# A causal mask moved from GpSimd behind the exponential to TensorE ahead of it

**Trace summary.** How to read it: one execution, slowest core, us unless ns; L and a number is a source line. 1 busy time by engine, 2 the same in 40 slices (tenths; PEclk the granted TensorE clock), 3 DMA queues, 4 the chain that set the end, 5 groups by cost and what they waited for, 6 DMA issues and landing times.

```text
span 999.6 us, 20521 instructions; the slowest of 8 cores (992.8 to 999.6 us)
## 1 busy us (share of the span) xinstructions
PE 870.9 (87%) x5228; PEld 468.8 (47%) x5228; DVE 765.2 (77%) x986; ACT 729.1 (73%) x1380; POOL 242.3 (24%) x283
## 2 busy tenths in 40 slices
PE   1788978989868888799888999988999999999977
PEld 1345635544456555555444644543444444444423
DVE  1957776566685799868989788888999687877876
ACT  3474674857647788788989799888898686886846
POOL 3000000000065684624544350440403002000200
PEclk9889998999987999899999899999999999999989
DMA  9972002007063422420222000001900013042302
GB/s 208 191 160 64 1 21 66 1 1 112 17 107 64 86 44 43 75 54 2 43 86 42 3 2 2 1 2 22 172 10 1 1 54 127 22 158 85 96 1 84
DMA packets 16525, 58.26 MB, mean 58 GB/s; under 512 B 2464, under 2 KB 2592, under 8 KB 13472
## 3 DMA queue, kind: packets, MB, share of 16 engines
q0 software_dynamic: 5328, 29.13, 17.0%
q1 hardware_dynamic: 11088, 27.83, 8.3%
HBM read 77.70 MB, written 8.39 MB: 86 GB/s over the span
## 4 chain that ended last, share of the span: by engine, by line
PE 56%; DVE 19%; issue 10%; ACT 9%; POOL 3%; DMA 1%; SPq 1%; DVEq 1%; ACTq 0%; POOLq 0%
DVE racc L1314 11%; PE bk L857 7%; PE bk L1004 7%; PE bk L1006 7%; PE bk L1017 6%; PE bk L868 6%; PE bk L1046 5%; PE bk L1073 4%; PE bk L962 4%; PE bk L963 3%; POOL pt L1617 2%; ACT pt L1260 2%; DVE xh L1317 2%; PE bk L1084 1%; PE bk L894 1%
## 5 line engine op out<-in xcount | busy, mean ns | idle before, releaser
L1260 ACT ACTIVATE pt<-bk,rstdk 128x512 bf16<-128x512 f32 (+3 forms) x640 | 366.1, 624 | 59.3 <-PE bk L1006 28.2
L1314 DVE TENSOR_TENSOR racc<-racc,pt 128x1024 f32<-128x1024 f32 (+3 forms) x304 | 344.5, 1133 | 54.6 <-POOL pt L1617 21.4
L1004 PE MATMUL bk<-QpT,KcT 128*128 128x512 bf16 (+3 forms) x640 | 222.1, 351 | 16.0 <-ACT pt L1260 11.6
L1006 PE MATMUL bk<-QrT,KrT 128*128 128x512 bf16 (+3 forms) x640 | 221.9, 351 | 0.0
L1617 POOL TENSOR_TENSOR pt<-pt,maskb 128x256 bf16<-128x256 bf16 x128 | 135.7, 1074 | 269.8 <-ACT pt L1260 269.3
L1017 PE MATMUL bk<-pt,Vp 128*128 128x512 bf16 (+3 forms) x640 | 187.9, 349 | 7.8 <-POOL pt L1617 7.2
L1004 PEld LDWEIGHTS bk<-QpT,KcT 128*128 128x128 bf16 x640 | 62.7, 98 | 96.8 <-issue 53.8
L1017 PEld LDWEIGHTS bk<-pt,Vp 128*128 128x128 bf16 x640 | 61.7, 98 | 72.7 <-issue 15.8
L962 PE MATMUL bk<-w_kv,xk 128*128 128x192 bf16 x512 | 87.5, 266 | 2.7 <-ACT cst L1211 1.8
L963 PE MATMUL bk<-xk 128*128 128x128 bf16 x512 | 85.9, 235 | 0.0
L1006 PEld LDWEIGHTS bk<-QrT,KrT 128*128 128x128 bf16 x640 | 62.9, 98 | 45.0 <-issue 1.4
(11 more groups left out here) (185 smaller groups left out, 1378.0 us busy)
## 6 DMA issues: line engine op xcount, KB each, us to landing
xk<-x_kvT POOLq DMA_DIRECT2D x16, 1024.0 KB, 9.7
xo<-x_ownT SPq DMA_DIRECT2D x32, 260.0 KB, 3.4
outT<-outst SPq DMA_DIRECT2D x32, 256.0 KB, 2.0
x<-x_resT SPq DMA_DIRECT2D x3, 2048.0 KB, 9.3
s_w_o<-w_o POOLq DMA_DIRECT2D x1, 2048.0 KB, 16.6
s_w_plg<-w_plg POOLq DMA_DIRECT2D x1, 2048.0 KB, 28.5
x1z<-x_resT SPq DMA_DIRECT2D x1, 1536.0 KB, 7.0
posq_i<-pos_own SPq DMA_DIRECT2D x1, 1024.0 KB, 11.6
```

Of the source, the lines that this page charges most:

```text
L1004: pe.matmul(ps[:, c0:512], lhsT=KcT[:, kb * 128:(kb + 1) * 128], rhs=QpT[a][:, h, c0:512], start=True, stop=False)
L1006: pe.matmul(ps[:, c0:512], lhsT=KrT[:, kb * 128:(kb + 1) * 128], rhs=QrT[a][:, h, c0:512], start=False, stop=True).then_inc(*sig("s", a, b))
L1260: act.activation(out=pt[:, b % NPT, c0:512], in_=bank("S", a, b)[:, c0:512], func=AF.Exp, scale=rstdk[:, kb, h:h + 1], bias=0.0).then_inc( ...
L1314: return dve.tensor_tensor(out=out_, in0=a, in1=b, op=op)
```

**Starting point.**

- time, median of 3 runs: 1001.21 us (998.73 to 1013.79)
- the profiled execution, span of its slowest core: 999.6 us (cores: 992.8 to 999.6 us)
- TensorE matmuls busy: 870.9 us (87%), 5228 instructions
- VectorE busy: 765.2 us (77%)
- ScalarE busy: 729.1 us (73%)
- GpSimd busy: 242.3 us (24%), of which the mask 135.7 us in 128 instructions
- the chain that ended last, by engine: PE 56%, DVE 19%, issue 10%, ACT 9%, POOL 3%

**Reference program.**

```python
BATCH, SEQ, Q_BLOCK, N_HEADS, NEG_INF = 2, 8192, 128, 4, -1e30

def one_block(args):
    qb, bi = args
    s = jnp.einsum('bqhd,bkhd->bhqk', qb, k, preferred_element_type=jnp.float32) * scale
    q_pos = bi * Q_BLOCK + jnp.arange(Q_BLOCK)
    mask = k_pos[None, :] <= q_pos[:, None]
    s = jnp.where(mask[None, None], s, NEG_INF)
    pr = jax.nn.softmax(s, axis=-1).astype(v.dtype)
    return jnp.einsum('bhqk,bkhd->bqhd', pr, v)
...
x = x + jnp.concatenate([y_attn, y_conv], axis=-1) @ w_o
gate = jax.nn.sigmoid(rms_norm(x, g_pl) @ w_plg)
return x + gate * (p_i @ w_pl)
```

**Patch.** In a tile with an edge, a third matmul adds the mask to the scores in PSUM: the identity times a tile of 0 and -1e30, for 128 columns. The exponential then makes the zeros, and the step `k` on GpSimd goes; `v` and `r` wait for the exponential itself. In the planner `k` is taken out and `s` has 0.06 us more on TensorE for such a tile; all other durations and rests stay. Two waits of VectorE for loads in the last window stand at two steps in place of one.

```diff
@@ amount
-    return {"s": {PE: 0.44 * n}, "e": {ACT: 0.26 + 0.43 * n}, ...
+    return {"s": {PE: 0.44 * n + (0.06 if block_of(m, it) >= 16 * m else 0.0)}, "e": {ACT: 0.26 + 0.43 * n}, ...
@@ needed
-    elif kind == "k":
+    elif kind == "v":
+        after((("e", m, b), 0))
+    elif kind == "r":
         after((("e", m, b + 1), 0))
-    elif kind == "v":
-        after((("k", m, b - b % 2) if block_of(m, b) >= 16 * m else ("e", m, b), 0))
-    elif kind == "r":
-        after((("k", m, b) if block_of(m, b) >= 16 * m else ("e", m, b + 1), 0))
@@ plan
-                 Flow([("k", m, it) for m, it in tiles if block_of(m, it) >= 16 * m and it % 2 == 0], 1),
@@ tensor_program
-                pe.matmul(ps[:, c0:512], lhsT=KrT[:, kb * 128:(kb + 1) * 128], rhs=QrT[a][:, h, c0:512],
-                          start=False, stop=True).then_inc(*sig("s", a, b))
+                if kb >= 16 * a:
+                    pe.matmul(ps[:, c0:512], lhsT=KrT[:, kb * 128:(kb + 1) * 128], rhs=QrT[a][:, h, c0:512],
+                              start=False, stop=False)
...
+                    mask = (c0 // 128 % 2) * 4 + kb % 4
+                    pe.matmul(ps[:, c0:c0 + 128], lhsT=idb[:], rhs=maskb[:, mask, :], start=False,
+                              stop=True).then_inc(*sig("s", a, b))
+                else:
+                    pe.matmul(ps[:, c0:512], lhsT=KrT[:, kb * 128:(kb + 1) * 128], rhs=QrT[a][:, h, c0:512],
+                              start=False, stop=True).then_inc(*sig("s", a, b))
             elif kind == "v":
-                if kb >= 16 * a:
-                    pe.wait_ge(*on("pm", a, b - b % 2))
-                else:
-                    pe.wait_ge(*on("pt", a, b))
+                pe.wait_ge(*on("pt", a, b))
@@ vector_program, "r"
-                if kb >= 16 * a:
-                    dve.wait_ge(*on("pm", a, b))
-                else:
-                    dve.wait_ge(*on("pt", a, b + 1))
+                dve.wait_ge(*on("pt", a, b + 1))
@@ gpsimd_program
-            elif kind == "k":
...
-                pool.wait_ge(*on("pt", a, b + 1))
-                edge = pt[:, b % NPT:b % NPT + 2, c0:c0 + 128]
-                mask = (c0 // 128 % 2) * 4 + r % 4
-                tt(edge, edge, maskb[:, mask:mask + 2, :], ALU.mult).then_inc(*sig("pm", a, b))
@@ _host_inputs
-    tri = np.where(np.arange(128)[:, None] <= np.arange(128)[None, :], 1.0, 0.0).astype(np.float32)
-    hidden = np.zeros((128, 128), np.float32)
-    seen = np.ones((128, 128), np.float32)
+    tri = np.where(np.arange(128)[:, None] <= np.arange(128)[None, :], 0.0, -1e30).astype(np.float32)
+    hidden = np.full((128, 128), -1e30, np.float32)
+    seen = np.zeros((128, 128), np.float32)
```

More of the change, by code:

```diff
@@ L147 @@
         "pg": [{PE: 0.88}, {PE: 0.88}, {}, {ACT: 0.6}, {ACT: 0.63}, {ACT: 0.63, PE: 0.45}, ADD, ADD, {}],
-        "s": [{}], "e": [{}], "k": [{POOL: 1.1}], "v": [{}], "r": [{}]}
+        "s": [{}], "e": [{}], "v": [{}], "r": [{}]}
 STEPS = {kind: len(work) for kind, work in WORK.items()}
@@ L165, in amount @@
     n = (512 - c0_of(m, block_of(m, it))) / 512.0
-    return {"s": {PE: 0.44 * n}, "e": {ACT: 0.26 + 0.43 * n}, "v": {PE: 0.22 * n}, "r": {DVE: 0.3 + 1.04 * n}}[kind]
+    return {"s": {PE: 0.44 * n + (0.06 if block_of(m, it) >= 16 * m else 0.0)}, "e": {ACT: 0.26 + 0.43 * n}, "v": {PE: 0.22 * n}, "r": {DVE: 0.3 + 1.04 * n}}[kind]
 TAKES = {("uk", 0): lambda a, b: [("uk", a, b)],
@@ L1005, in tensor_program @@
                           stop=False)
-                pe.matmul(ps[:, c0:512], lhsT=KrT[:, kb * 128:(kb + 1) * 128], rhs=QrT[a][:, h, c0:512],
-                          start=False, stop=True).then_inc(*sig("s", a, b))
+                if kb >= 16 * a:
+                    pe.matmul(ps[:, c0:512], lhsT=KrT[:, kb * 128:(kb + 1) * 128], rhs=QrT[a][:, h, c0:512],
+                              start=False, stop=False)
+                    if a == 0 and b == 0:
+                        pe.wait_ge(*on("maskb"))
+                        pe.wait_ge(*on("idb"))
+                    mask = (c0 // 128 % 2) * 4 + kb % 4
[4 more added lines that the diff above has]
+                              start=False, stop=True).then_inc(*sig("s", a, b))
             elif kind == "v":
@@ L1578, in vector_program @@
             elif kind == "wc" and st == 1:
-                if b == 0:
+                if b < 2:
                     dve.wait_ge(*on("x1in", a))
-                if b == 6:
+                if b >= 6:
                     dve.wait_ge(*on("x1in_y"))
```

**Forecast.** It took TensorE as nearest to a limit in attention. The chain loses 12 us of mask wait and 6 us of sums and gains 12 us of matmuls: -6 us, a few more from buffers freed earlier; 991 us, range 972 to 1010.

**Outcome.** The kernel now needs 1.4% more time.

The changed kernel takes 1015.5 us, median of 19 runs (1012.12 to 1041.48), against 1000.84 us of 19 runs of the kernel before; the ratio is 1.0143, 95% interval 1.0119 to 1.0168. Ratios leave out the runs in which the cores of one die ran at a lower clock. It is 14 us slower, where 10 us faster was forecast, and it lies above the range.

A forecast was written before the change was run, and what follows sets the result against it.

The forecast's parts named there:

- within 2% of the time before: Whole kernel: the outcome given chance 0.53, against 0.32 for faster and 0.15 for slower by over 2%.
- a spread of either sign around the sum: Planner's order: planned anew, moving every other stage by an amount no row gives; it only widens the range.
- the wait for the mask lay on the path: Attention: GpSimd's mask stands between the exponential and both its readers, holding 3.8% of the chain, 25 us.
- a few us more: Attention: the shorter path from exponential to product frees the eight buffers earlier, gaining this beyond the -6 us.
- The mask's 25 us on the chain: Chain, 300 to 960 us: engines behind the mask wait for something else in about half the places, so 12 us gained.
- The slower sums beside GpSimd: VectorE's sums: overlap with GpSimd slows them; without it VectorE regains up to 35 us, the chain some 6 us.
- its 0.27 us: VectorE's sum of 1024 columns: 1.25 us alone, 1.52 us near a mask; multiplied by 128 for up to 35 us.
- about a sixth: VectorE's sums: the share of the up to 35 us regained that the chain carries, some 6 us.
- The matmuls: TensorE: 256 mask matmuls of 128 columns at 0.054 us, 14 us, more if weight loads don't hide; 10 to 14 counted.
- The strongest way to slower: TensorE limits throughout, weight loads double the 128-column matmuls' cost, the mask's wait was only slack: 1001 + 28 - 7 = 1022 us.

**Why the prediction was wrong.**

**The main cause: the new order.** The change took GpSimd's step out of the planner and gave the scores of a tile with an edge 0.06 us more, and the list scheduler then made another order of all the work. With the new instructions and the planner of before, and so the old order, the kernel took 985.07 us, 0.9829 of the time before; with the planner of the change it took 1015.5 us, 1.0143. So the mask's move won 17 us (0.0171 of 1001 us), and the order lost 31 us (0.0314 of it). That the time still lies within 2% of the time before, which the prediction held likeliest, is this gain and this loss nearly cancelling, and so luck.

The prediction saw that the order would be planned anew, but took this as a spread of either sign around the sum and gave it no term; that is the step that failed. A term could have been asked for: which stages does the planner interleave, and which of them gates a later one? The planner's own times, which it adds up from its durations without the chip, gave the sign: its last step ends at 981 us in the old order and at 994 us in the new one. They did not give the size, as the same instructions lost 30 us (985.07 and 1015.5 us).

**How the order costs time.** In the new order attention got ahead of the making of the keys: by 500 us 206 of the 640 exponentials had started, against 182 in the kernel before and 192 with the new instructions in the old order. By the planner's rule a step of attention that can begin no later than one of the keys goes first; with that tie turned round by 0.01 us, 136 had started by then, and the load behind the last keys stood at 503 us. In the changed kernel the last key group was ready some 28 us later than before (the load of the output weights, which waits for it, started at 722 in place of 694 us). No run shows which of the planner's two edits did it. In the planner's own times the last keys end at 671 us in the old order and at 703 us in the new one, at 698 us with only GpSimd's step taken out and at 710 us with only the 0.06 us added, so by these either edit alone makes them late.

Two losses follow. First, window 3, the last, ran into keys that were only being made: from 700 to 720 us TensorE was busy for 14.7 of 20 us (18.9 before), the granted clock fell to 0.56, and a 512-column matmul took 0.43 in place of 0.21 us. On the clock, the Trainium skill, "TensorE: Matmul & The Clock Gate", section "Wait — 56ns, not 53.3ns?", gives 426.7 ns from start to start for 512 columns at 1.2 GHz; the trace agrees, with 0.43 us. Another hole lies at 520 to 540 us, with 15.0 of 20 us (19.4 before). With the keys put early (the rest of their flow 0.29 in place of 0.3 us) and the output projection held late, the kernel took 1000.0 us, ratio 0.9975, so the late keys cost 17 us; the runs don't split this between the holes. Attention then ended at 918.5 in place of 932.2 us, and 81 in place of 82 us of the span lay behind it.

Second, the output projection began at 810 in place of 780 us, so 82 us of the span instead of 46 us lay behind the end of attention, with 8.3 us of TensorE waiting at 920 us behind a load of x that attention had covered before. With the output projection alone moved 20 us earlier it took 1004.72 us, ratio 1.0034, 11 us less: attention, with more of it in between, ended at 958 us, and 46 us lay behind it. With keys and outputs early it took 986.63 us. The converse holds too: the kernel before, its mask on GpSimd, with its output projection 33 us later, took 1017.26 us. (It also has two waits for loads at two steps in place of one, as the kernel that took 985.07 us has.) That these two losses are the whole 31 us is not shown, as the runs that undo them move keys and outputs further than the change did.

**That the wait for the mask lay on the path, and that its loss would pay: right in kind, too small in size.** The forecast was -6 us and "a few us more". In the old order the measured gain is 17 us: attention ended at 935.6 in place of 953.5 us, and what lay behind it took 45 in place of 46 us.

- The mask's 25 us on the chain were counted half, 12 us. ScalarE's wait for late sums (25.6 us before) fell to 9.6 us in the old order, and TensorE's and VectorE's waits for GpSimd to nothing, but VectorE's wait for the exponential rose from 12.3 to 21.4 us. The runs don't split the 17 us by wait.
- The slower sums beside GpSimd: forecast up to 35 us of VectorE, measured 344.5 - 326.1 = 18 us in the same order. They lie mostly in the narrow tiles with an edge (a sum of 2 x 256 columns took 872 ns before and 724 ns then); the full-width sums, most of the 304, changed from 1254 to 1233 ns only. So not all 128 masks cost a sum its 0.27 us. The row that was taken for a sum of 1024 columns alone, 1.25 us at 762.20 us, is a sum of 768 columns beside the mask; just before the mask one of 1024 takes 1.24 us (at 756.04 us), so the 0.27 us came out by luck. And "about a sixth" is the sums' share of the chain; the chain carries 0.168 x 660 = 111 of their 344.5 us, about a third. The Trainium skill, "GPSIMD Engine Reference", section "1. Specifications", has GpSimd's SBUF interfaces shared with VectorE, with contention for VectorE's instructions with two SBUF inputs, as these sums are; the trace agrees, with the 872 and 724 ns.

**The matmuls: the price of one was right, the sum on the path was high.** One takes 0.06 us, as a quarter of a 512-column matmul said, and its weight load hid. Left out of the changed kernel, all 256 gave back 7 us (ratio 1.0075 in place of 1.0143), where 10 to 14 were counted. That they fall in narrow tiles, where TensorE has room, may be why, but no run shows it, and none leaves them out in the old order.

**The strongest way to slower** was put down to TensorE's limit and dear weight loads, 1022 us (the 7 us that it takes off again are not derived). The time did end on that side, but not by that way: with all 256 matmuls the kernel can take 985 us.

**What to carry to other kernels.**

When a planner or list scheduler makes the order, an edit to its steps is two changes, and they must be timed apart: run the new instructions in the old order first. If the planner adds up times of its own, read the end of both orders ahead of a forecast; here it had the sign. After a local gain, look for the stages that share the engine and that later work waits for (here keys, then weights, then outputs): the stage that got faster can starve them, and what is lost stands elsewhere in the span. A tie between flows decided by their place in a list is a choice that nobody made; 0.01 us of rest here moved the time by 29 us.

**What was not expected of the hardware.**

Here a hole of TensorE cost more than its idle time. Between 710 and 730 us of the changed kernel TensorE was busy 7.74 and 8.19 of 10 us, but at a granted clock of 0.56 and 0.59, near the lower level of 1.2 GHz, and dense work after 723 us still ran at 0.43 us for 512 columns until 728 us. A matmul of 128 columns with a weight load of its own took no more than a quarter of a 512-column one's 0.21 us, 0.06 us from its start to the next (704.74 to 704.80 us).
